# Neighbourhood attention with halved rows and a multiplied bias, and mixer stages without common fences

**Trace summary.** How to read it: one execution, slowest core, us unless ns; L and a number is a source line. 1 busy time by engine, 2 the same in 40 slices (tenths; PEclk the granted TensorE clock), 3 DMA queues, 4 the chain that set the end, 5 groups by cost and what they waited for, 6 DMA issues and landing times.

```text
span 1999.8 us, 31421 instructions; the slowest of 8 cores (1982.5 to 1999.8 us)
## 1 busy us (share of the span) xinstructions
PE 1850.0 (93%) x12704; PEld 994.6 (50%) x12704; DVE 750.5 (38%) x1243; ACT 749.3 (37%) x1164; POOL 129.3 (6%) x157
## 2 busy tenths in 40 slices
PE   4999999999999888969899999988869999999998
PEld 2444344444544566654466666653435444344443
DVE  1343422425532211115634544543535142513327
ACT  4510011115532355652167777772235101010115
POOL 1010000000101000011200000001100010000000
PEclk9999999999999999989999999998979999999999
DMA  9360513231613143424301010004272061314004
GB/s 201 89 85 1 74 22 38 37 42 22 60 15 34 17 39 36 45 27 38 37 1 18 4 15 2 1 1 40 24 105 43 1 85 22 53 24 71 1 1 168
DMA packets 148921, 81.99 MB, mean 41 GB/s; under 512 B 90224, under 2 KB 137616, under 8 KB 148784
## 3 DMA queue, kind: packets, MB, share of 16 engines
q0 software_dynamic: 143760, 61.42, 26.7%
q1 hardware_dynamic: 5024, 18.58, 2.7%
HBM read 133.00 MB, written 8.39 MB: 71 GB/s over the span
## 4 chain that ended last, share of the span: by engine, by line
PE 87%; DVE 4%; DMA 4%; ACT 3%; issue 1%; POOL 0%; DVEq 0%; ACTq 0%; POOLq 0%
PE P L409 15%; PE B L381 14%; PE P L682 8%; PE P L390 7%; PE B L390 7%; PE B L960 5%; PE B L676 4%; PE P L944 4%; DMA R<-ffn_w_up 2%; PE P L765 2%; PE P L767 2%; PE P L1154 2%; PE P L727 1%; PE B L781 1%; PE B L727 1%
## 5 line engine op out<-in xcount | busy, mean ns | idle before, releaser
L422 ACT ACTIVATE R<-B 128x512 f32<-128x512 f32 x176 | 105.0, 597 | 696.2 <-PE B L381 696.1
L381 PE MATMUL B<-hT,R 128*128 128x512 bf16 x1408 | 337.6, 383 | 11.4 <-DMA R<-ffn_w_up 9.3
L409 PE MATMUL P<-R 128*128 128x512 bf16 x1408 | 313.0, 379 | 1.0 <-DVE xs L455 0.3
L1035 ACT ACTIVATE R<-P 128x1024 bf16<-128x1024 f32 x256 | 255.2, 1024 | 97.9 <-PE P L950 51.6
L381 PEld LDWEIGHTS B<-hT,R 128*128 128x128 bf16 x1408 | 137.9, 98 | 179.6 <-issue 18.8
L409 PEld LDWEIGHTS P<-R 128*128 128x128 bf16 x1408 | 132.2, 98 | 175.4 <-issue 28.9
L455 DVE SCALAR_TENSOR_TENSOR xs<-P,xs 128x512 f32<-128x512 f32 x256 | 176.9, 691 | 112.8 <-PE P L409 112.1
L682 PE MATMUL P<-hT,R 128*128 128x512 bf16 x768 | 185.7, 386 | 0.0
L960 PE MATMUL B<-R 128*128 128x129 bf16 x2048 | 162.8, 220 | 10.4 <-DVE R L1070 8.3
L390 PE MATMUL B<-hT,R 128*128 128x512 bf16 x704 | 167.9, 382 | 0.0
L960 PEld LDWEIGHTS B<-R 128*128 128x128 bf16 x2048 | 133.2, 98 | 67.5 <-DVE R L1070 21.6
(11 more groups left out here) (169 smaller groups left out, 1902.2 us busy)
## 6 DMA issues: line engine op xcount, KB each, us to landing
R<-ffn_w_gate POOLq DMA_DIRECT2D x22, 512.0 KB, 9.2
R<-ffn_w_up POOLq DMA_DIRECT2D x22, 512.0 KB, 11.9
R<-ffn_w_down POOLq DMA_DIRECT2D x6, 1536.0 KB, 17.4
y<-R SPq DMA_DIRECT2D x16, 512.0 KB, 2.6
R<-w_in POOLq DMA_DIRECT2D x28, 256.0 KB, 7.3
xs<-x SPq DMA_DIRECT2D x3, 2048.0 KB, 17.1
R<-w_gate POOLq DMA_DIRECT2D x24, 256.0 KB, 5.4
R<-nab POOLq DMA_DIRECT2D x4, 1344.0 KB, 16.0
```

What stands on the lines that cost most here:

```text
L381: ins = e.matmul(pg, lhsT=wgs[s][sl][:, k, cc * 128:(cc + 1) * 128], rhs=hT[:, k, n * 512:(n + 1) * 512], start=(k == 0), stop=(k == KD - 1))
L409: ins = e.matmul(bk(4 + d % 2), lhsT=actT[:, c, t * 128:(t + 1) * 128], rhs=wds[gi % 2][:, c, j * 512:(j + 1) * 512], start=(c == 0), stop ...
L422: e.activation(out=sgs[u % 2], in_=bk(u % 2), func=AF.Silu)._wait_ge(sm[f"f{s}_gate"], u + 1).then_inc(sm[f"f{s}_silu"], 1)
L1035: e.activation(out=dE[U % 3], in_=pairs[U % 2][:, :], func=AF.Exp, bias=-SLOPES[blk // 4] * 512.0 * abs(kt // 4 - blk % 4))._wait_ge(sm["d ...
```

**Starting point.**

- time, median of 3 runs: 2003.91 us (2002.52 to 2024.06)
- profiled execution, its own time: 2001.59 us
- its span, slowest core (core 4): 1999.8 us
- spans of the 8 cores: 1982.5 to 1999.8 us
- mean granted TensorE clock of the cores: 0.978 to 0.983
- TensorE matmul busy: 1850.0 us, 93%
- VectorE / ScalarE busy: 750.5 us / 749.3 us
- chain that ended last: PE 87%, DVE 4%, DMA 4%, ACT 3%

**Task.**

```python
x = x + 0.5 * swiglu(rmsnorm(x, ffn1_norm), ffn1_w_gate, ffn1_w_up, ffn1_w_down)
h = rmsnorm(x, mix_norm)
proj = h @ w_in            # q, k, v of the mixers
# neighbourhood attention: grid of 32 x 64 tokens, 8 heads of 64, window 8 x 16
logits = einsum('bhqd,bhrqcd->bhqrc', q_row, k_win) * 64 ** -0.5 + bias   # bias from na_rpb
y_na = (softmax(logits) @ v_win) @ w_br_na
y_diff = differential_attention(...) @ w_br_diff    # 4 heads, two maps
y_mem = memory_attention(...) @ w_br_mem            # 4 heads, 256 memory tokens
g = sigmoid(h @ w_gate + b_gate)
x = x + (g[0] * y_na + g[1] * y_diff + g[2] * y_mem) @ w_out
x = x + 0.5 * swiglu(rmsnorm(x, ffn2_norm), ffn2_w_gate, ffn2_w_up, ffn2_w_down)
return rmsnorm(x, final_norm)
```

**Change tried.** In neighbourhood attention the score matmul takes only the 64 rows of its head (row halves), the bias matmul is gone, and exp(bias) is multiplied into exp(score) by VectorE; ScalarE takes exp of the bias table, in pieces. A unit is now a query tile with both heads, 64 units in all; scores of one head stand in one PSUM pair, 640 columns, one buffer for each head. In each unit of the first three pairs of heads stands one job: one of the 12 projection steps of the next pair (12 of 16 units) or the transposes of four tiles. PSUM evictions of projections move from ScalarE to VectorE. The fences are gone; each first use waits for what it needs. Merges take the gate matmuls of pieces 0 and 1 before they wait for the branch, their buffers lie elsewhere, their first weights are asked for earlier, and the output projection's weights are asked for when differential attention ends. Some constants of differential attention are set ahead of the merge.

```diff
-        def fence(e, k):
-            e.drain().then_inc(sm["fence"], 1)
-            e.wait_ge(sm["fence"], 4 * k)
...
             if c >= 2:
-                e.wait_ge(sm["g_gp"], 32 * b + 4 * (c - 1))
-            e.dma_start(out=wbrs[sl], in_=kpn(wbr_d[b][:, c * 128:(c + 1) * 128])).then_inc(sm[f"wm{sl}"], 16)
...
+            e.dma_start(out=wbrs[sl], in_=kpn(wbr_d[b][:, c * 128:(c + 1) * 128])).then_inc(sm[f"wm{sl}"], 16)
...
+        def pe_merge(e, b, branch_ready):
+
+            def gate(i):
+                c, n = i // 4, i % 4
+                if n == 0:
+                    e.wait_ge(sm[f"wm{c % 2}"], 32 * (4 * b + c // 2 + 1))
+                for k in range(KD):
+                    ins = e.matmul(bk(3 + i % 3), lhsT=wgts[c % 2][:, k, :], rhs=hT[:, k, n * 512:(n + 1) * 512],
+                                   start=(k == 0), stop=(k == KD - 1))
+                    if k == 0 and i >= 3:
+                        ins._wait_ge(sm["g_sig"], 32 * b + i - 2)
+                ins.then_inc(sm["g_gp"], 1)
+
+            def output(i):
+                c, n = i // 4, i % 4
+                for k in range(4):
+                    ins = e.matmul(bk(i % 3), lhsT=wbrs[c % 2][:, k, :], rhs=oT[:, k, n * 512:(n + 1) * 512],
+                                   start=(k == 0), stop=(k == 3))
+                    if k == 0 and i >= 3:
+                        ins._wait_ge(sm["g_y"], 32 * b + i - 2)
+                ins.then_inc(sm["g_yp"], 1)
+
+            gate(0)
+            for i in range(32):
+                if i + 1 < 32:
+                    gate(i + 1)
+                if i == 0:
+                    branch_ready()
+                output(i)
 
...
+        NAJ = {("p", 0, i): i for i in range(12)}
+        NAT = {}
+        for i in range(64):
+            hp, t = i // 16, i % 16
+            if t % 4 != 1 and hp < 3:
+                NAT[i] = ("p", hp + 1, t - (t + 2) // 4)
+            elif t % 4 == 1 and i > 1:
+                NAT[i] = ("T", (i - 5) // 4, 0)
+            if i in NAT:
+                NAJ[NAT[i]] = len(NAJ)
+        NAJ["T", 15, 0] = len(NAJ)
...
+        def pe_na(e):
+            def bank(job):
+                return bk((7, 2)[job % 2])
+
+            def project(hp, p, job):
+                w, n = p // 4, p % 4
+                if n == 0:
+                    e.wait_ge(sm[f"a_w{w}"], 16 * (hp + 1))
+                if job >= 2:
+                    e.wait_ge(sm["a_free"], job - 1)
+                if w < 2:
                     for k in range(KD):
-                        ins = e.matmul(bk(6 + n % 2), lhsT=wsl[li % 2][w][:, k, :], rhs=hT[:, k, n * 512:(n + 1) * 512],
+                        ins = e.matmul(bank(job), lhsT=nw[w][:, k, :], rhs=hT[:, k, n * 512:(n + 1) * 512],
                                        start=(k == 0), stop=(k == KD - 1))
...
+                ins.then_inc(sm["a_job"], 1)
...
+            def scores(i):
+                hp, t = i // 16, i % 16
+                kt0, _, w = window(i)
+                if t == 0:
+                    e.wait_ge(sm["a_free"], NAJ["p", hp, 7] + 1)
+                if i:
+                    e.wait_ge(sm["a_exp"], 2 * i)
+                for c in range(w):
+                    kt = kt0 + c
+                    for hh in range(2):
+                        r = slice(64 * hh, 64 * hh + 64)
+                        ins = e.matmul(pairs[hh][:, c * 128:(c + 1) * 128], lhsT=nk[hp % 2][r, kt * 128:(kt + 1) * 128],
+                                       rhs=nq[hp % 2][r, t * 128:(t + 1) * 128], start=True, stop=True)
+                ins.then_inc(sm["a_s"], 1)
+
+            def values(i):
+                hp = i // 16
+                kt0, _, w = window(i)
+                if i >= 2:
+                    e.wait_ge(sm["a_on"], i - 1)
+                if i % 16 == 0:
+                    e.wait_ge(sm["a_free"], NAJ["p", hp, 11] + 1)
+                    e.wait_ge(sm["a_one"], 2)
+                for hh in range(2):
+                    for c in range(w):
+                        ins = e.matmul(bk(i % 2)[:, hh * 65:(hh + 1) * 65], lhsT=nE[i % 2][hh][:, c * 128:(c + 1) * 128],
+                                       rhs=nv[hp % 2][:, kt0 + c, hh, :], start=(hh == 0 and c == 0), stop=(c == w - 1),
                                        skip_group_check=True)
...
+                        if c == 0:
+                            ins._wait_ge(sm["a_mul"], 2 * i + hh + 1)
+                ins.then_inc(sm["a_pv"], 1)
...
+            for p in range(12):
+                if p == 1:
+                    e.wait_ge(sm["g_y"], 30)
+                project(0, p, p)
+            e.wait_ge(sm["g_sig"], 32)
+            scores(0)
+            for i in range(64):
+                if i < 63:
+                    scores(i + 1)
+                if i in NAT:
+                    kind, a, p = NAT[i]
+                    if kind == "p":
+                        project(a, p, NAJ[NAT[i]])
+                    else:
+                        turned(a, NAJ[NAT[i]])
+                values(i)
+            turned(15, NAJ["T", 15, 0])
...
+            def bias(hp, c0, c1):
+                if c0 == 0:
+                    e.wait_ge(sm["nab"], 16 * (hp + 1))
+                e.activation(out=nb[hp % 2][:, c0:c1], in_=nb[hp % 2][:, c0:c1], func=AF.Exp).then_inc(sm["a_bias"], 1)
+
+            for c in range(8):
+                bias(0, 672 * c, 672 * c + 672)
+            for i in range(64):
+                w = window(i)[2]
+                for hh in range(2):
+                    if hh == 0:
+                        e.wait_ge(sm["a_s"], i + 1)
+                    e.activation(out=nE[i % 2][hh][:, 0:128 * w], in_=pairs[hh][:, 0:128 * w], func=AF.Exp
+                                 ).then_inc(sm["a_exp"], 1)
+                if i < 48 and i % 16 >= 8:
+                    c = i % 16 - 8
+                    bias(i // 16 + 1, 672 * c, 672 * c + 672)
...
+            def weighted(i, hh):
+                hp = i // 16
+                _, v0, w = window(i)
+                if i % 16 == 0 and hh == 0:
+                    e.wait_ge(sm["a_bias"], 8 * (hp + 1))
+                E = nE[i % 2][hh][:, 0:128 * w]
+                e.tensor_tensor(out=E, in0=E, in1=nbt[hp % 2][:, hh, v0:v0 + w, :].rearrange("p v q -> p (v q)"), op=ALU.mult
+                                )._wait_ge(sm["a_exp"], 2 * i + hh + 1).then_inc(sm["a_mul"], 1)
+
+            def normed(i):
+                o2 = bk(i % 2)[:, 0:130].rearrange("p (h c) -> p h c", h=2)
+                rc = stat[:, 44 + 2 * (i % 2):46 + 2 * (i % 2)]
+                if i >= 2:
+                    e.wait_ge(sm["a_on"], i - 1)
+                e.reciprocal(out=rc, in_=o2[:, :, 64])._wait_ge(sm["a_pv"], i + 1).then_inc(sm["a_rc"], 1)
+                if i >= 8:
+                    e.wait_ge(sm["a_job"], NAJ["T", i // 4 - 2, 0] + 1)
+                e.tensor_tensor(out=notok[i % 8].rearrange("p (h c) -> p h c", h=2), in0=o2[:, :, 0:64],
+                                in1=rc.unsqueeze(2).to_broadcast([128, 2, 64]), op=ALU.mult
+                                )._wait_ge(sm["a_rc"], i + 1).then_inc(sm["a_on"], 1)
+
+            e.wait_ge(sm["g_y"], 32)
+            for b in range(2):
+                e.memset(nv[b][:, :, :, 64:65], 1.0).then_inc(sm["a_one"], 1)
+            for p in range(12):
+                free("p", 0, p)
+            for i in range(65):
+                if i < 64:
+                    weighted(i, 0)
+                    weighted(i, 1)
+                if i:
+                    normed(i - 1)
+                    if i - 1 in NAT:
+                        free(*NAT[i - 1])
...
+        def pool_df(e):
+            e.wait_ge(sm["d_zero"], 6)
             load_df_aug(e, 0)
-            e.wait_ge(sm["d_zero"], 5)
...
+        def dve_df_con(e):
+
+            e.wait_ge(sm["a_mul"], 128)
+            e.wait_ge(sm["lam"], 5)
+            e.memset(rv(92544, 8192, BF16), 0.0).then_inc(sm["d_zero"], 1)
...
-            e.tensor_scalar(out=sublnc, in0=par[:, 440:441], scalar1=1.0 - LAM_INIT, scalar2=None, op0=ALU.mult
-                            ).then_inc(sm["d_zero"], 1)
+            e.wait_ge(sm["g_yp"], 64)
+            e.wait_ge(sm["g_m"], 32)
             for b in range(2):
-                e.memset(dk[b][0][64:128, :], 0.0)
-                if b == 0:
-                    e.memset(rv(92544, 8192, BF16), 0.0)
+                e.memset(dk[b][0][64:128, :], 0.0).then_inc(sm["d_zero"], 1)
                 e.memset(dk[b][1][0:64, :], 0.0).then_inc(sm["d_zero"], 1)
-                e.memset(dv[b][:, :, 128:129], 1.0).then_inc(sm["d_zero"], 1)
-            e.wait_ge(sm["lam"], 5)
             for n in range(4):
                 free_k(bk(3 + n), 0, n, n)
             for g in range(4):
                 free_v(bk(3 + (4 + g) % 5), 0, g, 4 + g)
-            e.wait_ge(sm["d_zero"], 5)
             free_q(bk(6), 0, 8)
...
+                elif i == 0:
+                    e.wait_ge(sm["g_sig"], 96)
+                elif i >= 2:
```

(182 more changed lines are left out.)

95 lines of the change are left out of this document (8 added, 87 removed).

**Forecast.** TensorE was taken to set the time wherever the change acts. About 65 us from borders and 27 from attention, up to 45 with extras, made about 100 us together: 1900 us predicted, 8 times in 10 between 1870 and 1935.

**Effect.** Faster: a run takes 4.7% less time than it did.

The changed kernel took 1917.41 us (median of 4 runs, 1903.58 to 1931.8) against 2003.31 us (2002.52 to 2024.06): ratio 0.9525, interval 0.94 to 0.9649, about 95 us faster; the fastest runs of the two are 98.9 us apart (2002.52 and 1903.58).

The account below looks back on a forecast made before the run.

Parts of the forecast that it names:

- 27 us in the attention: Neighbourhood attention: some 220 us before would fall to 193 us, a gain of 27.
- 65 us at the borders: Stage borders: early loads, gate pieces, the differential attention head, other borders and slow-clock starts were summed to about 65 us.
- cheaper products and overlap: Neighbourhood attention: with these two extras the gain of 27 us could grow up to 45 us.
- the price of a unit with a projection: Neighbourhood attention: scores, values and one projection step near 2.9 us on TensorE, taken as 3.0 us for 36 units.
- Ten scores: Neighbourhood attention unit: 10 score matmuls on TensorE take 0.6 us; overlapping row halves might save up to 17 us overall.
- Ten values of 65 columns: Neighbourhood attention unit: 10 value matmuls on TensorE take 0.6 us.
- VectorE was held to be just under TensorE: Neighbourhood attention unit: two products up to 0.8 us each, an eviction and 0.46 us of norm make 2.8 us.
- Units without a projection: Neighbourhood attention: the loop of scores and exps costs about 2.1 us; 2.3 us was taken for 28 units.
- a border ahead of the first merge: Start of the first merge: one of three other borders, about 10 us by the chain of waits.
- The head of differential attention: Start of differential attention: 25.1 us at clock 0.86; four VectorE clears stay, so 8 us were counted as gain.
- The slow-clock starts: Stage starts with a lowered TensorE clock: 27 us more were to be gained.
- The way to lose: Neighbourhood attention: exp, product and values run serially, 4.6 us for 64 units plus 21, 315 us; kernel about 2030 us.

**Why the prediction was right, and where its terms were not.**

The forecast was 1900 us, some 100 us less; the kernel took 1917.4 us in the median and 1903.6 us at its fastest, 86 to 99 us less. The direction was right and so was the size, but two terms were wrong in opposite directions and nearly cancelled, which is luck. The forecast's own terms, 27 us in the attention and 65 us at the borders, add up to 92 us; its 100 counts on part of the extra (up to 18 us) that it allowed for cheaper products and overlap.

**The main cause.** Neighbourhood attention went from 220.7 to 172.2 us, and five gaps of TensorE at the stage borders, 47.7 us together, closed to 0.4 us. In the attention, with one score buffer for each head, it takes both halves of the rebuild. With the shorter score work kept but the next pair's projections in a row, the attention took 222.6 us, and the whole kernel 1957.0 us at its fastest. With the projections spread but 128-row scores and bias matmuls, it took 212.7 us, and the kernel 1945.3 us. Shorter work by itself leaves TensorE waiting for the exps (47.4 us against 22.3), since scores have one buffer, and its clock at half for more than half of the stage; the projections, independent of the exps, fill that wait: 1.74 us of projection make a unit 0.52 us longer, 2.52 against 2.00 us. Spreading by itself meets a TensorE that is already busy. The kernel before had four score buffers, and what shorter work alone would give there is not shown.

**Attention forecast at 193 us, measured 172.2 us.** The step that failed is the price of a unit with a projection: 3.0 us was taken, 2.52 us were measured; over 36 units that is 17 of the 21 us. Ten scores were priced at 0.6 us, overlap being kept as a possible extra; the two row halves do overlap, and from the first score to the projection it takes 0.38 us. Ten values of 65 columns were priced at 0.6 us, but from the first value matmul to the next scores it takes 0.40 us. VectorE was held to be just under TensorE, with up to 0.8 us a product; 640 bf16 columns took 0.49 us, so products, norm and eviction came to about 2.1 us (2 x 0.49 + 0.46 + 0.69) and set nothing. Units without a projection were priced at 2.3 us; at full clock they took 2.00 us, and the last ones 2.26 us, though at half the clock, which was not foreseen.

**Borders forecast at 65 us, measured about 50.** The largest was right in size and cause: the output projection's wait of 20.8 us for its weights is gone. With weights asked for late, and no fence, the kernel took 1939.8 us at its fastest, 36.2 us more, and TensorE waited 20.9, 9.0 and 6.3 us for loads. With fences put back and loads left early it took 1914.3 us, 10.7 us more. So it was mostly the place of the loads (the queue that asks for them had stood in the same fences), less the common stop.

Three parts of that sum were smaller or not there. About 10 us were taken for a border ahead of the first merge; the gap between matmuls there was 0.8 us before, the rest lies in the memory attention's own tail, and the merge starts at 572.8 us after 572.7. The head of differential attention was to give 8 us; the whole stage became 2.9 us shorter, or 5.4 with the 2.5 us gap ahead of it that is counted above: its four clears of 1.76 us still stand on VectorE behind the merge, ahead of the first eviction, as the forecast had allowed. The slow-clock starts shrank: the merges began with 3.4, 5.7 and 5.6 us at half clock before, and with 0, 2.6 and 3.1 us after. But they took 86.1, 85.0 and 86.7 us after 84.7, 85.8 and 85.8: TensorE now waits inside them for branch weights, which are asked for behind the gate's, 3.1, 0.7 and 2.2 us.

**The way to lose** was a unit in which exp, product and values run one after another, at 4.6 us. They do run one after another, but beside the projection: in one unit of the changed kernel's profile the exps start at 726.88 us and the values at 728.45 us, and TensorE projects from 726.71 us until then.

One thing is left open: how the 48.5 us would divide between the row halves and the bias matmul. A run that put the bias matmuls alone back behind half-row scores took 2015.8 us at its fastest, but there the changes between 64 and 128 rows were the cost, so it separates nothing.

**What to carry to other kernels.**

Where an engine's work is cut and a one-buffered loop with another engine stands behind it, the cut pays only as far as other work fills the loop: look for work that does not depend on the loop (here the next pair's projections), and put one piece into each turn. At a stage border, first see whether the wait ends with a load or with a signal; here moving loads ahead was worth some 36 us and removing the common stop 11 us. Group matmuls by the rows that they use.

**What the runs showed of the hardware.**

- Changing the rows that matmuls use is dear. With two 64-row matmuls and two 128-row matmuls in turn, four took 0.38 us (0.16 us from half to full, 0.22 us back), where 128-row matmuls step at 56 ns. The Trainium skill ("TensorEngine Tiling (Array Packing)", Key Properties) says that a change of the tiling mode drains TensorE; the trace agrees, in that the next matmuls start 0.16 and 0.22 us later. With the same matmuls all at 128 rows a unit with a projection took 3.15 us instead of 3.93. The changed kernel has two such switches in a unit.
- Two row halves ran side by side without alternation in the program: with all of one head's scores first, ten took 0.46 us up to the projection, against 0.38 us alternated. The Trainium skill ("TensorE: Matmul & The Clock Gate", Part 3: Packing small matmuls — row/col tiling) says that tiles in different row groups run concurrently; the trace agrees, alternated pairs start 3 to 4 ns apart.
- The last 16 units, which have no projection, ran at a granted clock of 0.50 (1.2 GHz), though no wait in them was longer than 1.2 us. With the projections in a row, every pair of heads had such a stretch of 30.7 us or more. With 128-row scores and bias matmuls the last units kept a granted clock of 1.00 (2.4 GHz), with waits just as long (up to 1.2 us). So the waits do not tell the two apart; what in the work brings the clock down is not shown. The stretch in the changed kernel, core 0, busy time of each engine, clock behind them:

```profile
799.60:831.10 31.50, 20.29 (x278) 15.66 (x280) 20.23 (x63) 17.86 (x28) 0.00 (x0) 0.50 0.32 28
```
